# A long kernel's last stage on one core: ten buffers for the late rows of U, four buffer sets for the late groups of V, and the first tile's end put behind the products

**Profile.** One profiled execution on the slowest core, in us unless ns is written; L12 is line 12 of the kernel. 1 busy time (PEld: TensorE's weight loads), 2 busy tenths in 40 slices (PEclk: granted clock), 3 DMA queues, 4 the chain that ended last, 5 costly groups with the idle time before them and its releaser, 6 DMA issues.

```text
span 3558.8 us, 46875 instructions
## 1 busy us (share of the span) xinstructions
PE 2608.7 (73%) x19064; PEld 2188.7 (61%) x19064; DVE 2151.5 (60%) x3916; ACT 1089.7 (31%) x1576; POOL 1155.8 (32%) x1028
## 2 busy tenths in 40 slices
PE   7999889999898778988889999886885100233354
PEld 7998789989787767877779777774681000000000
DVE  5554556455556799888777677663467866444300
ACT  4444445443442434333444333441240000000000
POOL 0000000000000001444255555323407566777575
PEclk9999989999999989998899999998996555556578
DMA  5554345645543436988889999877649788999898
GB/s 174 178 165 152 117 155 173 196 136 167 165 149 99 160 123 212 369 304 297 283 336 407 403 368 366 300 284 269 254 129 366 253 279 273 363 409 409 322 405 354
DMA packets 259062, 918.70 MB, mean 258 GB/s; under 512 B 31584, under 2 KB 33280, under 8 KB 258336
## 3 DMA queue, kind: packets, MB, share of 16 engines
q0 software_dynamic: 147456, 536.94, 40.1%
q1 hardware_dynamic: 111392, 378.77, 31.7%
HBM read 899.73 MB, written 15.86 MB: 257 GB/s over the span
## 4 chain that ended last, share of the span: by engine, by line
PE 44%; DVE 19%; POOL 14%; DMA 13%; issue 7%; ACT 3%; SPq 0%; DVEq 0%; ACTq 0%; POOLq 0%
PE PS L517 9%; PE PS L519 9%; PE PS L518 9%; DMA US<-in_peer_u,IDX 8%; POOL US L1969 5%; POOL US L1980 4%; DMA US<-in_peer_v,IDXT 4%; DVE WL L1314 4%; DVE US L1351 3%; PE PS L536 3%; PE PS L537 3%; PE PS L538 2%; PE PS L571 2%; PE PS L673 2%; POOL VD L1980 2%
## 5 line engine op out<-in xcount | busy, mean ns | idle before, releaser
L1969 POOL DMA_INDIRECT US<-in_peer_u,IDX x512 | 627.9, 1226 | 1996.2 <-DVE GW L1459 1313.0
L517 PE MATMUL PS<-XH,WH 128*128 128x256 f32 (+1 forms) x3136 | 907.9, 290 | 68.1 <-DVE WL L1314 43.6
L518 PE MATMUL PS<-XL,WH 128*128 128x256 f32 (+1 forms) x3136 | 898.1, 286 | 0.0
L519 PE MATMUL PS<-XH,WL 128*128 128x256 f32 (+1 forms) x3136 | 897.9, 286 | 0.0
L1314 DVE TENSOR_TENSOR WL<-RAW,WH 128x1024 fp32r<-128x1024 f32 x616 | 741.2, 1219 | 132.0 <-ACT WH L903 130.5
L903 ACT ACTIVATE WH<-RAW 128x1024 fp32r<-128x1024 f32 x616 | 640.7, 1051 | 439.6 <-PE PS L538 239.9
L517 PEld LDWEIGHTS PS<-XH,WH 128*128 128x128 f32 x3136 | 601.7, 192 | 111.5 <-issue 53.8
L519 PEld LDWEIGHTS PS<-XH,WL 128*128 128x128 f32 x3136 | 602.8, 192 | 0.0
L518 PEld LDWEIGHTS PS<-XL,WH 128*128 128x128 f32 x3136 | 600.9, 192 | 0.0
L1351 DVE CUSTOM_DVE_ANT_0 US<-US,HNB 128x1024 f32<-128x1024 f32 x256 | 312.9, 1226 | 249.6 <-DMA US<-in_peer_u,IDX 245.2
L1980 POOL DMA_INDIRECT US<-in_peer_v,IDXT x316 | 330.8, 1047 | 202.1 <-issue 90.9
(11 more groups left out here) (287 smaller groups left out, 4144.9 us busy)
## 6 DMA issues: line engine op xcount, KB each, us to landing
RAW<-in_halves SPq DMA_DIRECT2D x616, 512.0 KB, 4.6
US<-in_peer_u,IDX POOLq DMA_INDIRECT x512, 6.6
rows<-HW SPq DMA_DIRECT2D x10, 512.0 KB, 3.6
US<-in_peer_v,IDXT POOLq DMA_INDIRECT x316
HW<-in_x SPq DMA_DIRECT2D x8, 512.0 KB, 6.4
DT<-in_decay SPq DMA_DIRECT2D x16, 256.0 KB, 5.6
BV<-in_b_in SPq DMA_DIRECT2D x16, 256.0 KB, 6.2
values_seen<-VV SPq DMA_DIRECT2D x8, 512.0 KB, 2.7
```

The lines of the kernel that those rows point to most:

```text
L517: mm(PS[:, i, 0:hi - lo], wh[:, k, cols], xh[:, k, lo:hi], start=k == 0, stop=False)
L518: mm(PS[:, i, 0:hi - lo], wh[:, k, cols], xl[:, k, lo:hi], start=False, stop=False)
L519: t = mm(PS[:, i, 0:hi - lo], wl[:, k, cols], xh[:, k, lo:hi], start=False, stop=k == nk - 1)
L1969: go(out=US[:, m % NSLOT, :], out_offset=None, in_=d["peer_u_2"], in_offset=bass.IndirectOffsetOnAxis(ap=IDX[:, gb % 2, n:n + 1], axis=0)) ...
```

**Starting point.**

| what | value |
|---|---|
| median of 3 runs (lowest, highest) | 3562.59 us (3557.43, 3568.77) |
| the profiled execution's own time | 3560.15 us |
| its span in the profile | 3558.8 us |
| VectorE busy (DVE) | 2151.5 us, 60% |
| TensorE busy (PE) | 2608.7 us, 73% |
| GpSimd busy (POOL) | 1155.8 us, 32% |
| gathers of U: 512, mean issue | 1226 ns |
| dot products of the last two tiles: 256, mean | 1226 ns |

**Reference program.**

```python
def block(xb):                                    # 128 tokens, "a tile"
    q = (xb @ w_q).reshape(PEER_BLOCK, PEER_HEADS, 2, PEER_HALF)
    s = jnp.einsum('thpd,hpnd->thpn', q, sub_keys).astype(jnp.float32)
    s_top, i_top = lax.top_k(s, PEER_TOPK)
    cand = s_top[:, :, 0, :, None] + s_top[:, :, 1, None, :]
    ...
    best, pos = lax.top_k(cand, PEER_TOPK)
    expert = jnp.take_along_axis(cand_idx, pos, axis=-1)
    g = jax.nn.softmax(best, axis=-1)
    act = jax.nn.gelu(jnp.einsum('td,thkd->thk', xb, u[expert]), approximate=False)
    return jnp.einsum('thk,thkd->td', (g * act).astype(xb.dtype), v[expert])
```

**Change tried.**

- The late rows of U (256 to 511) rotate through ten buffers, the four slots of US and the six of RAW, instead of four. The RAW ones wait once until the last weight was split.
- The late groups of V rotate through four sets, the two of US, VC and VD; RAW is no longer one of them. The first two late sets are the two used beside the products.
- Fifty groups of V are paced beside the products instead of 46.
- The first tile's finish and close move from beside the products into the routing of tile 2. In tiles 2 and 3 the finish stands two groups later.

```diff
--- before.py
+++ after.py
@@ -25,11 +25,12 @@
 BLOCKS_SECOND = 26
 HALVES = 2 * (DEPTH * BLOCKS_LAYER + BLOCKS_SECOND)
 NSLOT = 4
+LATE_ROW = 256
 PACE = {"conv": 1.0, "head": 1.15, "gb": 0.2, "wo": 1.8, "none": 0.0, "second": 0.8, "qp": 1.6}
 ROUTE_COST = 0.8
 ROW_COST = 0.9
 TOKENS_COST = 1.8
-BESIDE_TOKENS = 46
+BESIDE_TOKENS = 50
 STRIP = 32
 
 
@@ -66,11 +67,11 @@
     n = len(route_parts(1))
     steps += rows[n:130] + [act[0]] + rows[130:132] + [weigh[0]] + rows[132:136] + [turn[0]]
     steps += both(rows[136:256], tokens[0:30])
-    steps += [act[1], tokens[30], finish[0], weigh[1], tokens[31], turn[1], close[0]] + tokens[32:BESIDE_TOKENS]
+    steps += [act[1], tokens[30], weigh[1], tokens[31], turn[1]] + tokens[32:BESIDE_TOKENS]
     beside = len(steps)
     n = BESIDE_TOKENS
-    for part in route_parts(2):
-        steps += [part, tokens[n]]
+    for k, part in enumerate(route_parts(2)):
+        steps += [part, tokens[n]] + ([finish[0]] if k == 1 else []) + ([close[0]] if k == 3 else [])
         n += 1
     for k, part in enumerate(route_parts(3)):
         steps += [part] + rows[256 + 2 * k:258 + 2 * k] + tokens[n:n + 1 if n < 64 else n]
@@ -80,8 +81,8 @@
     for gb in (2, 3):
         r = min(128 * gb + 130, 512)
         steps += [act[gb]] + rows[r:r + 2] + [weigh[gb]] + rows[r + 2:r + 6] + [turn[gb]]
-        steps += both(rows[r + 6:min(r + 128, 512)], tokens[32 * gb:32 * gb + 28])
-        steps += [finish[gb]] + tokens[32 * gb + 28:32 * gb + 32] + [close[gb]]
+        steps += both(rows[r + 6:min(r + 128, 512)], tokens[32 * gb:32 * gb + 30])
+        steps += [finish[gb]] + tokens[32 * gb + 30:32 * gb + 32] + [close[gb]]
     assert sorted(s[1] for s in steps if s[0] == "row") == list(range(512))
     assert [s[1] for s in steps if s[0] == "tokens"] == list(range(128))
     return steps, beside
@@ -97,10 +98,20 @@
     place, before, held, late = {}, {}, {}, 0
     for i, (kind, n, _, _) in enumerate(STEPS):
         if kind in ("tokens", "finish"):
-            q = len(place) % 2 if i < BESIDE else late % 5
+            q = len(place) % 2 if i < BESIDE else late % 4
             late += i >= BESIDE
             place[kind, n], before[kind, n], held[q] = q, held.get(q), (kind, n)
     return place, before
+
+
+def row_slot(m):
+
+    return m % NSLOT if m < LATE_ROW else (m - LATE_ROW) % (NSLOT + NRAW)
+
+
+def row_before(m):
+
+    return max((n for n in range(m) if row_slot(n) == row_slot(m)), default=None)
 
 
 SET, SET_BEFORE = sets_in_turn()
@@ -336,7 +347,7 @@
 
         PS = ctx.enter_context(nc.psum_tensor("PS", [128, 8, 512], F32))
         ACC = [PS[:, a:a + 2, :].rearrange("p a b -> p (a b)") for a in (4, 6)]
-        SETS = [US[:, NSLOT:NSLOT + 4, :], US[:, NSLOT + 4:NSLOT + 8, :], RAW[:, 0:4, :], VC, VD]
+        SETS = [US[:, NSLOT:NSLOT + 4, :], US[:, NSLOT + 4:NSLOT + 8, :], VC, VD]
 
         r0 = Area(r_area)
         YA = r0.put("YA", [128, 8, WA])
@@ -480,6 +491,10 @@
 
         seen_sets = [(0, NM, 0, 256), (256, NM + 128, 0, 128)]
 
+        def row_at(m):
+            s = row_slot(m)
+            return US[:, s, :] if s < NSLOT else RAW[:, s - NSLOT, :]
+
         def weight_at(v, c):
 
 
@@ -1342,13 +1357,12 @@
 
             def dot(m):
                 gb, n = divmod(m, 128)
-                s = m % NSLOT
-                dve.wait_ge(*dma(f"u_in{s}").at(m))
+                dve.wait_ge(*dma(f"u_in{row_slot(m)}").at(m))
                 for b in range(2):
                     dve.wait_ge(*sig("xl_done").at("Q", gb // 2, b, 1))
                 if gb > 1:
                     dve.wait_ge(*sig("tile_turned").at(gb - 2))
-                e.tensor_tensor_reduce(US[:, s, :], US[:, s, :], normed[gb // 2][:, gb % 2, :], 1.0, 0.0, ALU.mult,
+                e.tensor_tensor_reduce(row_at(m), row_at(m), normed[gb // 2][:, gb % 2, :], 1.0, 0.0, ALU.mult,
                                        ALU.add, AC[:, gb % 2, n:n + 1]).then_inc(*sig("dot_done").by(m))
 
             def weigh(gb):
@@ -1964,11 +1978,14 @@
             def rows_in(m):
                 gb, n = divmod(m, 128)
                 pool.wait_ge(*sig("indexed").at(gb))
-                if m >= NSLOT:
-                    pool.wait_ge(*sig("dot_done").at(m - NSLOT))
-                go(out=US[:, m % NSLOT, :], out_offset=None, in_=d["peer_u_2"],
+                before = row_before(m)
+                if before is not None:
+                    pool.wait_ge(*sig("dot_done").at(before))
+                elif m >= NSLOT:
+                    pool.wait_ge(*sig("lo_done").at(2 * HALVES - 1))
+                go(out=row_at(m), out_offset=None, in_=d["peer_u_2"],
                    in_offset=bass.IndirectOffsetOnAxis(ap=IDX[:, gb % 2, n:n + 1], axis=0)).then_inc(
-                       *dma(f"u_in{m % NSLOT}").by(m))
+                       *dma(f"u_in{row_slot(m)}").by(m))
 
             def tokens_in(v):
                 gb, i = divmod(v, 32)
@@ -2242,9 +2259,7 @@
 
             before, q = SET_BEFORE[kind, n], SET[kind, n]
             if before is None:
-                if q == 2:
-                    e.wait_ge(*sig("lo_done").at(2 * HALVES - 1))
-                elif q > 2:
+                if q > 1:
                     e.wait_ge(*sig("mm_qp").at(1, 15))
             elif before[0] == "tokens":
                 e.wait_ge(*sig("tokens_summed").at(before[1]))
```

**Predicted.** The prediction took the four slots to bound the last tiles' rows behind the products. Rows -59, tile 3's routing -24 and added groups +8 summed to -75 us, giving 3487 us, range 3462 to 3525.

**After the run.** Change in run time: -1.6%.

| | before | after |
|---|---|---|
| median (lowest, highest) | 3562.19 us (3557.43, 3568.77) | 3506.93 us (3500.95, 3509.34) |
| span of the profiled execution | 3558.8 us | 3507.2 us |

The ratio is 0.9838, with a 95% interval of 0.9825 to 0.985; by the medians it is 55 us less. The forecast was 75 us less, and the time lies inside its range. The median of the kernel before is here of four runs, one more than ahead of the prediction.

A forecast was written before the change was run, and what follows sets the result against it.

The forecast's parts named there:

- The rate of a row: Late rows behind the products: 1.36 us a row with ten buffers, saving 59 us over 111 rows.
- issue term: In the rows behind the products: a gather's issue on GpSimd, up to 1.24 us busy and 0.3 us between two.
- The way to a slower end: GpSimd's issue stays the limit, rows gain little, added groups stall TensorE: about 3580 us; chance of slower 0.04.
- The gain in the routing: Routing of tile 3: rows would lie ready, so about 24 of VectorE's 30.8 us wait for rows go.
- a cost of 8 us for the four added groups of V: Beside the products: the added groups' transfers cost TensorE, 88% busy there, about 8 us.
- The term put at nothing: Behind the products: the four added groups' transfers were mostly hidden there, so no gain was counted.
- the forecast's net of nothing: First tile's end: adds some 4 us to VectorE's routing and takes them from beside the products.
- behind the rows 0: From 3050 us on, where DMA is the limit: four sets instead of five change little.

**Why the prediction was right, and where its terms were off.**

**The direction and the main cause were right.** The main cause of the gain is the ten buffers for U's late rows. With only these taken back, to four slots, and all else changed, the kernel took 3565.86 us, as before (ratio 1.0004, 0.9988 to 1.002). With four slots GpSimd had to wait for a dot product before it could start the next gather, 28.2 us in 100, and started 53; with ten it never waited for one in that stretch, and started 70. The stage of rows, from the end of tile 3's routing to tile 2's last dot products, fell from 187.8 to 144.1 us.

**The rate of a row was mis-sized.** Forecast was 1.36 us a row and a gain of 59 us; measured was 1.50 us between rows 300 and 384 (1.90 before) and a gain of 45 us for the stage. The forecast named what would be left: a dot product of 1.22 us with its overhead, an issue of up to 1.24 us with 0.3 us between two, and the transfers at 1.28 us. Its 1.36 us lies below the 1.54 us that its own issue term can add up to, and it took the three as separate limits. They are not separate: a gather that starts during a dot product is held until that has ended, and ends 0.81 us after it (77 of 87 from 2850 to 2980 us). Its mean between rows 300 and 384 was 1.19 us where one alone takes 0.94, and with 0.3 us between two gathers that is the 1.50 us. With the late dot products cut to 64 columns the gathers took 0.95 us and followed every 1.25 us, at 410 GB/s. The Trainium skill, "SBUF — State Buffer", section "Who interferes with whom", says that a VectorE instruction with two SBUF inputs contends with a GpSimd instruction that reads SBUF, and that one with at most one SBUF input, outside the two-port modes, does not. The trace agrees: the gather reads its indices from SBUF, the dot product and the routing's 2.3 us two-input products hold it, and the routing's reductions of the same length do not (two gathers that each started under one with 1.2 us left took 0.93 us).

The way to a slower end that the forecast had named, that GpSimd's issue stays the limit, came in part: the issue is the limit of the rows, and they gained 45 us all the same. The forecast also put GpSimd's whole wait for free slots, 88.2 us, into the stretch of rows; from 2840 to 3050 us it was 57.1 us.

**The gain in the routing did not come.** The step said that of the 30.8 us that VectorE waits for rows during tile 3's routing, 24 would go, as rows would lie ready. That figure came from a window that reaches beyond the routing; inside it the wait was 24.5 us, so the step took nearly all of it away. VectorE waited 28.3 us there with ten buffers and 27.8 with four, and that routing took 126.7 and 126.6 us (123.7 before). Slots were not what those waits hung on in the changed order of steps; four slots without the first tile's store in GpSimd's queue were not tried. GpSimd takes its queue in order, and ahead of the first late row stand ten groups of V. The first tile's store, moved in among them, held that queue for 13.2 us: the first late row was issued 59.9 us behind the products' end instead of 43.2, and VectorE stood 16.2 us for it. With the first tile's end put back beside the products the waits were 19.8 us and that routing took 118.1 us. The forecast had counted the moved end as 4 us of VectorE's work, which is what tile 2's routing shows (42.9 to 46.8 us), but not the buffer that it holds.

**Beside the products the terms cannot be parted sharply.** Forecast was a cost of 8 us for the four added groups of V, and no gain behind the products, where their transfers were called hidden. With 46 groups instead of 50 the kernel took 3509.43 us against 3506.93, a difference smaller than the spread of the runs. The term put at nothing was not nothing: with 46 groups tile 3's routing took 137.6 us instead of 126.7, as 16 more gathers stand between its rows, the rows won back 8 us of it, and all from the products' end took 4 us more. What the four groups cost beside the products is not shown; TensorE's waits for gathers of V there were 2 to 6 us shorter without them, between 2400 and 2700 us.

Moving the first tile's end was worth more than the forecast's net of nothing: with it put back the kernel took 3522.35 us, as GpSimd then stands 32.2 us for the store beside the products and TensorE waits 34.2 us for V's gathers instead of 20.5 between 2400 and 2500 us. Its worth was measured with 50 groups and ten buffers only. By the spans the products took 20 us longer with it, but this end moves by up to 15 us between executions of kernels with the same code up to there.

**Behind the rows about 10 us went that had not been forecast.** The turn of tile 2's weights took 2.7 us less, the stage in which rows of U and groups of V are mixed 4.4, and the last stage, V alone, 2.4. The last two are there with four slots as well (333.3 and 181.4 us, where before it was 337.7 and 183.6), so they do not come from the ten buffers. With 46 groups they took 333.5 and 181.9 us, and with the first tile's end put back 334.8 and 181.6, so the four groups and the moved end hardly carry them either; whether it is the four sets or the later finish was not tried. Four sets with the earlier finish would wait in a circle: the fourth group behind it needs the set that the finish holds, and the close waits for that group.

The sum, in us, forecast and then measured by the stages of the two profiled executions: rows -59, -45; routing of tile 3 -24, +3; routing of tile 2 +4, +4; beside the products +4 (8 for the groups, less 4 for the moved end), -3.5 and uncertain; behind the rows 0, -10. Two terms fell short by 41 us together and the others gave back some 17. That the time came inside the range was luck in this respect: without what they gave back it would have been near 3528 us, just above the range's upper end of 3525.

**What to carry to other kernels.**

When a rotation of buffers is the limit, take from the trace the next limit with all engines running at once: here a gather's issue, 0.94 us alone, was 1.19 us beside the other engine's dot products, and a rate below that issue with its 0.3 us to the next was too good. Before counting a wait as a buffer's, look at what stands ahead of the late work in an in-order queue; a store that holds a buffer in that queue moves its whole length with it, here 13.2 us. Where the end of a stage varies by 15 us between executions of the same code, a term of a few us in it is judged by the waits inside the stage, and by the stages behind it.

**What the runs showed of the hardware.**

The DMA engines' busy share is not the room that is left: it stood at 0.97 with 358 GB/s in the changed kernel's stretch of rows, and the same gathers reached 410 GB/s at 1.03 once the dot products were short. The hold of gathers by dot products works nearly one way in the stage of rows: the dot products took 1225 ns with ten buffers, as with four, also where they started during a gather, while the gathers beside them went from 0.94 to as much as 1.98 us. In three places of the changed kernel a gather that started 0.03 to 0.04 us behind a dot product's start came through in 0.94 us, and there the dot product took 1.29 us.

The phase between the two engines seems to matter as well. With the same row code a gather followed every 1.50 us in the changed kernel, 1.43 with the first tile's end beside the products and 1.41 with 46 groups, and the mean issue was 1.19, 1.13 and 1.10 us. A gather that starts just ahead of a dot product's end loses little, one that starts just behind the next one's start loses over 1 us; why the phase settled differently stays open.
